# Gated delta net heads: the convolution steps, the key and query products and the value SiLU in other places between the levels

### What is the reference?

```python
def gdn_mixer(h, w_in, w_conv, a_log, dt_bias, w_onorm, w_out):
    proj = h @ w_in
    qkv, z, beta_logit, a_logit = jnp.split(proj, ...)
    qkv = jax.nn.silu(causal_conv(qkv, w_conv))          # 4 taps
    q, k, v = jnp.split(qkv, 3, axis=-1)
    q = q * lax.rsqrt(jnp.sum(q * q, axis=-1, keepdims=True) + EPS) * (1.0 / math.sqrt(d))
    k = k * lax.rsqrt(jnp.sum(k * k, axis=-1, keepdims=True) + EPS)
    ...
    o = chunk_gated_delta(q, k, v, g, beta)
    o = o * lax.rsqrt(jnp.mean(o * o, axis=-1, keepdims=True) + EPS) * w_onorm
    return (o * jax.nn.silu(z)) @ w_out

def chunk_gated_delta(q, k, v, g, beta):
    L = jnp.where(strict, einsum(k_beta, k) * decay, 0.0)
    T = lax.linalg.triangular_solve(eye + L, eye, lower=True, unit_diagonal=True)
    u = T @ v_beta
    w = T @ (k_beta * jnp.exp(g_cum))
    qk = jnp.where(causal, einsum(q, k) * decay, 0.0)
    # scan over chunks: v_new = u - w @ state; o = q_dec @ state + qk @ v_new; state = ...
```

### What was edited?

The query and key product `qk` is made in level 1 and the transpose of the keys, `kt`, in level 2 (before: the other way round), with `GDN_USES` to match. On VectorE the four steps of the value convolution leave the head's start: two go behind level 1, one each behind levels 2 and 3. The two products with `kt` move from behind the transpose of level 1 to ahead of the subtraction of level 3; the product with `qk` moves from level 2 to level 1. The SiLU of the values on ScalarE moves from level 3 to level 4. The copy of the taps no longer counts as a step of its own, and the steps of the next head's convolutions are grouped anew.

```diff
@@ GDN_USES
-            + ["w1", "dt1", "kt", "w2", "dt2", "qk", "w3", "dt3", "w4", "dt4", "vt"]
+            + ["w1", "dt1", "qk", "w2", "dt2", "kt", "w3", "dt3", "w4", "dt4", "vt"]
@@ gdn_pe, head
             halves(f"dt{l}", b.s, b.w)
             if l == 1:
+                products("qk", 0)
+            if l == 2:
                 token_major("kt", 1)
-            if l == 2:
-                products("qk", 0)
@@ gdn_act, head
-            if l == 3:
+            if l == 4:
                 e.eng.wait_ge(K.sem("gdn_conv"), i * 3 + 3)
                 act(b.x[:, 2, :], b.t[:, 2, :], ACT.Silu).then_inc(K.sem("gdn_silu"), 1)
@@ gdn_dve, convolutions
             step(v.tensor_copy(b.taps, K.param[:, bass.ds(j * 12 + K.cols["gdn_w_conv"], 12)]))
-            yield
@@ gdn_dve
-    take(first, 5)
+    take(first, 4)
@@ gdn_dve, head
-        take(conv_v, 2)
         ring.wait("gi", i)
...
         st.step(v.tensor_copy(b.egl.unsqueeze(2), by_block(ring.bank("grow")[:, :])[:, :, GC - 1:GC]))
-        take(conv_v, 1)
         e.eng.wait_ge(K.sem("gdn_decay"), i + 1)
...
+            if l == 3:
+                ring.wait("kt", i)
+                src = by_block(ring.bank("kt")[:, :])
+                st.step(v.tensor_tensor(b.kbe, src, across(b.hf), ALU.mult))
+                ring.read("kt", v.tensor_tensor(b.kd, src, b.dt[:, :, GC - 1:GC].broadcast_to([P, NG, P]), ALU.mult))
             ring.wait(f"dt{l}", i)
             ring.read(f"dt{l}", v.tensor_tensor(b.tt, b.tt, by_chunk(ring.bank(f"dt{l}")[:, 0:NG * CH]), ALU.subtract))
             ring.wait_read(f"dt{l}", i)
             v.transpose(flat_s, flat_t).then_inc(K.sem("gdn_s"), 1)
             if l == 1:
-                ring.wait("kt", i)
-                src = by_block(ring.bank("kt")[:, :])
-                st.step(v.tensor_tensor(b.kbe, src, across(b.hf), ALU.mult))
-                ring.read("kt", v.tensor_tensor(b.kd, src, b.dt[:, :, GC - 1:GC].broadcast_to([P, NG, P]), ALU.mult))
-                take(conv_v, 1)
-            if l == 2:
                 ring.wait("qk", i)
                 ring.read("qk", v.tensor_tensor(b.qkt, by_block(ring.bank("qk")[:, :]), b.dt, ALU.mult))
-            if l in (2, 3):
-                take(conv, 1)
+            if l < 4:
+                take(conv_v, (2, 1, 1)[l - 1])
         ring.wait("vt", i)
...
-        take(conv, 1)
+        take(conv, 2)
         ring.wait("dt5", i)
```

### What did one profiled run look like?

One profiled execution on the slowest core, in us unless ns is written; L12 is line 12 of the kernel. 1 busy time (PEld: TensorE's weight loads), 2 busy tenths in 40 slices (PEclk: granted clock), 3 DMA queues, 4 the chain that ended last, 5 costly groups with the idle time before them and its releaser, 6 DMA issues.

```text
span 2752.4 us, 41868 instructions
## 1 busy us (share of the span) xinstructions
PE 2680.1 (97%) x13878; PEld 2137.5 (78%) x13878; DVE 1367.5 (50%) x2435; ACT 1213.1 (44%) x1883; POOL 1071.2 (39%) x803
## 2 busy tenths in 40 slices
PE   7999999999999999999999999999999999999999
PEld 6887777767777777778887788887677877788886
DVE  7335333676666567676755321128753353321126
ACT  5224433544444455565544432235554463433234
POOL 5544333423233333443344444444412213444442
PEclk9999999999999999999999999999999999999999
DMA  4332222211121221222223333333211202333331
GB/s 160 96 96 81 83 72 72 69 54 55 37 61 44 70 69 61 78 76 69 69 69 92 92 96 95 93 109 92 77 39 41 66 31 69 99 93 97 93 107 54
DMA packets 59641, 211.87 MB, mean 77 GB/s; under 512 B 6688, under 2 KB 7072, under 8 KB 59552
## 3 DMA queue, kind: packets, MB, share of 16 engines
q1 hardware_dynamic: 57744, 206.89, 24.6%
q10 hardware_dynamic: 1520, 2.75, 0.3%
q0 software_dynamic: 288, 1.05, 0.1%
HBM read 208.57 MB, written 2.10 MB: 77 GB/s over the span
## 4 chain that ended last, share of the span: by engine, by line
issue 36%; PE 23%; POOL 17%; DVE 2%; POOLq 0%; ACT 0%; DVEq 0%
POOL weights_low L374 17%; PE bank L1323 6%; PE bank L1325 6%; PE bank L1324 6%; PE bank L1427 2%; PE bank L1409 0%; PE bank L1450 0%; PE bank L1434 0%; DVE work L1761 0%; PE bank L1535 0%; DVE activations_low L454 0%; PE bank L1516 0%; PE bank L1540 0%; PE bank L1512 0%; DVE residual L2374 0%
## 5 line engine op out<-in xcount | busy, mean ns | idle before, releaser
L374 POOL TENSOR_TENSOR weights_low<-weights_raw,weights_high 128x512 fp32r<-128x512 f32 x776 | 1042.3, 1366 | 1539.4 <-ACT weights_high L358 1520.6
L1323 PE MATMUL bank<-activations_high,weights_high 128*128 128x512 f32 x2912 | 1184.4, 407 | 38.5 <-POOL weights_low L374 16.8
L1325 PE MATMUL bank<-activations_high,weights_low 128*128 128x512 f32 x2912 | 1141.4, 392 | 0.0
L1324 PE MATMUL bank<-activations_low,weights_high 128*128 128x512 f32 x2912 | 1140.6, 392 | 0.0
L1323 PEld LDWEIGHTS bank<-activations_high,weights_high 128*128 128x128 f32 x2912 | 550.0, 189 | 176.2 <-issue 20.1
L1325 PEld LDWEIGHTS bank<-activations_high,weights_low 128*128 128x128 f32 x2912 | 549.5, 189 | 117.2
L1324 PEld LDWEIGHTS bank<-activations_low,weights_high 128*128 128x128 f32 x2912 | 550.8, 189 | 110.0 <-issue 8.4
L358 ACT ACTIVATE weights_high<-weights_raw 128x1024 fp32r<-128x1024 f32 x384 | 404.0, 1053 | 302.3 <-PE bank L1325 294.8
L2864 DVE TENSOR_TENSOR mixed<-bank,mixed 128x512 f32 (+1 forms) x48 | 33.2, 692 | 193.9 <-PE bank L1325 193.9
L2808 ACT ACTIVATE to_split<-work 128x512 f32<-128x512 f32 x64 | 40.5, 632 | 184.0 <-DVE work L2850 184.0
L2850 DVE SCALAR_TENSOR_TENSOR work<-bank,rstd 128x512 f32<-128x512 f32 x64 | 44.2, 690 | 144.4 <-PE bank L1325 138.6
(11 more groups left out here) (452 smaller groups left out, 3272.9 us busy)
## 6 DMA issues: line engine op xcount, KB each, us to landing
weights_raw<-weights SPq DMA_DIRECT2D x388, 512.0 KB, 3.6
out_t<-residual SPq DMA_DIRECT2D x8, 256.0 KB, 2.1
residual<-x_t ACTq DMA_DIRECT2D x2, 512.0 KB, 7.1
residual<-x_t POOLq DMA_DIRECT2D x2, 512.0 KB, 9.9
work<-p_t ACTq DMA_DIRECT2D x2, 512.0 KB, 4.2
const<-consts SPq DMA_DIRECT2D x1, 713.0 KB, 12.6
const<-consts SPq DMA_DIRECT2D x1, 321.0 KB, 11.5
root<-positions ACTq DMA_DIRECT2D x1, 256.0 KB, 3.1
```

Source lines behind the costliest of these rows:

```text
L374: K.nc.gpsimd.tensor_tensor(K.w_lo[:, s, part], K.raw[:, s, part], K.w_hi[:, s, part].bitcast(F32), ALU.subtract).then_inc(K.job_sems["low ...
L1323: K.nc.tensor.matmul(dst, wh, K.act_hi[:, t, :], start=k == 0, stop=False)
L1324: K.nc.tensor.matmul(dst, wh, K.act_lo[:, t, :], start=False, stop=False)
L1325: ins = K.nc.tensor.matmul(dst, wl, K.act_hi[:, t, :], start=False, stop=k == len(tiles) - 1)
```

### How long did it take before?

| | |
|---|---|
| median of 3 runs | 2754.53 us (2754.22 to 2754.71) |
| the profiled execution | 2754.22 us, span 2752.4 us |
| TensorE matmuls busy | 2680.1 us, 97% of the span |
| VectorE, ScalarE, GpSimd busy | 1367.5, 1213.1, 1071.2 us |
| stretch 569 to 912 us (the heads) | TensorE 337.26 us of 343.00 busy, VectorE 232.50, ScalarE 156.54, GpSimd 103.99 |

### Did it help?

Run time went up by 0.61%.

The changed kernel takes 2771.99 us (2770.75 to 2772.80, 4 runs) against 2754.56 us for the kernel before: 17.4 us more, ratio 1.0061 (95% interval 1.0049 to 1.0073). Its profiled execution took 2773.18 us with a span of 2771.4 us. The granted TensorE clock is 0.995 of full speed, 0.994 before, so the clock has no part in it.

The account below looks back on a forecast made before the run. TensorE was taken to bound the heads (busy 337 of 343 us), so only its own waits count. Terms -3.4 + 8 + 3 gave some +7.5 us, or 2762 us, between 2755 and 2769.

Parts of the forecast that it names:

- The wait for the SiLU: Level 4: value SiLU and table load follow ScalarE's copy, so TensorE's value transposes wait 1.0 us in eight heads, +8 us.
- The strongest way to the other side: Table load precedes the level-4 copy, or TensorE finds values ready anyway, and key products fit; only the gain stays, 2751 us.
- The late subtraction of level 3: VectorE's added work meets GpSimd's pair before the level-3 subtraction; estimated 0.3 to 0.5 us a head, +3 us.
- the exchange of the two products moves no work: Levels 1 and 2: swapping the query-key product and the key transposes adds no time; no term in the sum.
- The saving at the head's start: First `w` waits less for VectorE: about 0.37 us six times, 2.2 us, plus 1.2 us in head 0; -3.4 us.

### Why was the prediction wrong in size and right in direction?

The forecast was slower, 2762 us with 2755 to 2769 as the range; 2772.0 us was measured, 17.4 us more than before instead of 7.5.

**The cause of the measured outcome.** TensorE, busy nearly all the time in the eight heads, got three new waits in each head: 1.07 us for the SiLU of the values, 1.08 us for a late subtraction of level 3 (ahead of the level-4 `w`), and 0.43 us (seven heads) for the subtraction of `dt5`. Against them stand 0.17 us saved at each head's start and 1.3 us once in head 0. With eight heads: 8.6 + 8.6 + 3.0 - 1.2 - 1.3 = 17.7 us, 17.4 measured.

**The wait for the SiLU: right.** The prediction put the table load (1.28 us) and the SiLU (0.63 us) behind the level-4 copy and got 1.0 us in each of eight heads. In the changed kernel they stand just there, and the wait is 8.0 us over eight heads. With the SiLU moved to level 4 and nothing else, the kernel took 2761.3 us against 2754.9 (ratio 1.0030) and the wait was 8.1 us. The strongest way to the other side, that the load might run ahead of the copy, did not come: it began 0.02 us after the copy's end. The Trainium skill (ScalarE: Activation LUTs, What ACT_TABLE_LOAD costs) puts the load at about 1283 ns, with which this trace's 1.28 us agrees; it also adds a drain of about 1380 ns for every switch to a different set, and here the SiLU starts 0.01 us after the load, so no such time shows behind it.

**The late subtraction of level 3: three times as large as forecast, by a term put at nothing.** The prediction gave this wait 0.3 to 0.5 us a head, +3 us, and it was 1.08 us a head, +8.6 us. It had named VectorE's work for the stretch (the convolution step, the level product, the two key products) and GpSimd's pair on top of it, and counted from the level-2 `dt` the level-4 `w` indeed started only 0.58 us later than before. The step that failed is its sentence that the exchange of the two products moves no work. It moves work on both engines. On VectorE it puts the two key products (1.3 us) ahead of this subtraction, which the prediction did count. On TensorE it puts the longer product with the queries into level 1 and the shorter transposes of the keys into level 2: from the level-2 `dt` to the level-3 `w` TensorE took 2.40 us before and 1.90 after, and so it wanted the subtraction 0.5 us sooner in every head, 4 us over eight. With the two products exchanged and nothing else changed, the kernel took 2760.5 us against 2754.9 and waited 0.6 us there in each head; counted from the level-2 `dt` that `w` was later by 0.13 us, the shorter level 2 is the rest. This split is worked out from starts in the traces; no run changes the length of level 2 alone.

VectorE's part needs GpSimd. The convolution step took 1.37 us instead of 0.75, and the level product 1.30 instead of 0.42. With the weight split on ScalarE moved one level on, so that GpSimd's pair lay elsewhere, they were back at 0.71 and 0.43 us, the wait fell from 7.7 to 0.5 us, and the kernel took 2765.3 us. With the convolution step taken out of level 2 the wait was gone too, at 2764.3 us. So the shorter level 2 does not make the wait by itself: without the convolution step none is listed, and without GpSimd's pair in the stretch 0.5 us in one head.

The Trainium skill (SBUF — State Buffer, Who interferes with whom) says that a VectorE instruction with two SBUF inputs, or in a two-port mode, and a GpSimd instruction that reads SBUF exclude each other for the length of an instruction, while others do not meet. The trace agrees: the steps with two SBUF inputs, L1760 and L1855, went from 0.75 and 0.42 to 1.37 and 1.30 us, and in the kernel before the key products, with one input from PSUM, took their 0.65 and 0.67 us in the middle of GpSimd's pair (from 755.70 us, the pair from 754.77 to 757.30).

**The wait at dt5: not in the prediction.** Between the product with the transposed values and that subtraction VectorE has two convolution steps instead of one, the first of them a multiplication of 1.35 us (0.48 undisturbed), and ahead of them the copy of the taps of 0.56 us, which stood in level 2 before. It costs 0.43 us a head, 2.3 us of waits in seven heads; the prediction has no term for it. It is not the late SiLU by itself: with only the SiLU moved there was no such wait, and with one of the two steps taken away it went, though the values still came late.

**The saving at the head's start: smaller.** Forecast were 2.2 us in the steady heads and 1.2 in head 0. Head 0 gave 1.28 (its wait fell from 2.08 to 0.80 us). In the steady heads the first `w` came 0.17 us sooner instead of 0.37. Three of the four value convolution steps had stood at the head's start (the fourth was behind level 1 already), and one of them in this path. That step of 1.35 us left it, but VectorE then stood for 0.72 us on ScalarE's exponential, so that 0.75 us were won; and a copy behind it met another GpSimd operation and lost 0.60 of them:

```profile
756.93 0.69 DVE L1840 TENSOR_TENSOR rstd<-squares,bank 128x512 f32<-128x512 f32 x1 [0.72 <-ACT squares L1640]
...
758.46 0.89 DVE L1845 COPY work<-rstd 64x256 f32<-64x256 f32 x1
```

That copy is 0.29 us in the kernel before; GpSimd worked from 757.91 to 759.21 us.

**What stays open.** That the three waits are all was not shown by a run without any of them: the run that moved the last convolution step away from `dt5` put 7.3 us at the state chain instead, and the one that also hid the SiLU behind a fill kept those. The account rests on the sum of distances in a steady head, 2.41 us against a period longer by 2.36 us, which leaves little room for a fourth cost. Where the late subtraction was gone, TensorE took 11.83 us from the first `w` to the level-4 `dt`, 11.84 in the kernel before.

### What carries over to other kernels?

Work taken out of one waiting place of a full pipeline has to stand somewhere else; before it is moved, list for the new place what must be done between the last release and the next wait, with the durations under what the other engines do in that very stretch, not the undisturbed ones. Two pieces of work that change places leave the total as it is, but not the length of each stretch: where the shorter one now stands (here 0.5 us shorter), every other engine has that much less time. An operation that needs another activation table carries the load with it: here 1.0 us was free between the copy and the transposes, and the load of 1.28 us with the SiLU of 0.63 overran it by a whole microsecond. And a slack that is smaller than the uncertainty of the work put into it is to be counted as a wait of the full overrun, once for every trip of the loop.

### What did the runs show of the hardware that was not expected?

A VectorE copy of 12 elements a partition took between 0.56 and 1.25 us when it met GpSimd's weight split, and 0.15 to 0.17 us is what copies of 4 elements took elsewhere. The collision also goes the other way: GpSimd's pair took 2.97 us where VectorE's convolution step and level product ran into it, and 2.52 us in the same place of the kernel before. VectorE's elementwise operations on 128x512 with one operand in PSUM kept their 0.65 to 0.69 us in every stretch that was looked at.
